# Fox attention and the GLA value product on one TensorE queue: the order of first scores, value blocks and gate logits

**Trace summary.** How to read it: one execution, slowest core, us unless ns; L and a number is a source line. 1 busy time by engine, 2 the same in 40 slices (tenths; PEclk the granted TensorE clock), 3 DMA queues, 4 the chain that set the end, 5 groups by cost and what they waited for, 6 DMA issues and landing times. The chain is left out here.

```text
span 875.5 us, 13964 instructions; the slowest of 8 cores (865.6 to 875.5 us)
## 1 busy us (share of the span) xinstructions
PE 826.8 (94%) x5476; PEld 704.7 (80%) x5476; DVE 557.4 (64%) x1005; ACT 443.5 (51%) x835; POOL 10.7 (1%) x17
## 2 busy tenths in 40 slices
PE   4999999999999999999999899788999999979997
PEld 4867787889989889999999878678999999833332
DVE  4654655569657688998988765477777777450001
ACT  6561432567645466645665634656666665231220
POOL 0100200000000000000000000000000000000000
PEclk9999998999999999999999999898999999968999
DMA  8826511335555156766766567149977677697995
GB/s 264 244 88 114 115 49 49 124 104 172 186 192 170 49 173 191 226 204 203 213 213 212 161 207 218 67 141 315 344 259 233 222 242 222 229 357 237 327 329 186
DMA packets 54865, 171.84 MB, mean 196 GB/s; under 512 B 6880, under 2 KB 15024, under 8 KB 54800
## 3 DMA queue, kind: packets, MB, share of 16 engines
q1 hardware_dynamic: 53744, 167.59, 59.8%
q0 software_dynamic: 1056, 3.36, 2.5%
HBM read 168.29 MB, written 2.64 MB: 195 GB/s over the span
## 5 line engine op out<-in xcount | busy, mean ns | idle before, releaser
L1882 DVE TENSOR_TENSOR w_lo<-raw,w_hi 128x1024 fp32r<-128x1024 f32 x177 | 216.5, 1229 | 21.9 <-ACT w_hi L1394 20.0
L1394 ACT ACTIVATE w_hi<-raw 128x1024 fp32r<-128x1024 f32 x177 | 184.7, 1049 | 53.7 <-PE ps L813 35.3
L737 PE MATMUL ps<-h_x,w_hi 128*128 128x448 f32 (+1 forms) x624 | 196.0, 377 | 6.4 <-DVE h_x L2388 3.8
L739 PE MATMUL ps<-h_x,w_lo 128*128 128x224 f32 (+1 forms) x624 | 163.6, 262 | 0.0
L737 PE MATMUL ps<-a_x,w_hi 128*128 128x448 f32 x448 | 143.0, 378 | 2.9 <-DVE a_x L1915 1.8
L737 PEld LDWEIGHTS ps<-h_x,w_hi 128*128 128x128 f32 x624 | 118.8, 190 | 14.8 <-issue 4.0
L739 PEld LDWEIGHTS ps<-h_x,w_lo 128*128 128x128 f32 x624 | 120.9, 194 | 0.0
L739 PE MATMUL ps<-a_x,w_lo 128*128 128x224 f32 x448 | 117.9, 263 | 0.0
L737 PE MATMUL ps<-mid_x,w_hi 128*128 128x384 f32 x352 | 104.8, 370 | 3.2 <-DVE mid_x L2406 2.2
L737 PEld LDWEIGHTS ps<-a_x,w_hi 128*128 128x128 f32 x448 | 83.9, 187 | 12.0 <-DVE a_x L1915 2.3
L739 PE MATMUL ps<-mid_x,w_lo 128*128 128x192 f32 x352 | 89.6, 255 | 0.0
(11 more groups left out here) (307 smaller groups left out, 1185.4 us busy)
## 6 DMA issues: line engine op xcount, KB each, us to landing
raw<-in_weights SPq DMA_DIRECT2D x195, 512.0 KB, 4.7
raw_more<-in_weights SPq DMA_DIRECT2D x55, 512.0 KB, 8.3
raw_last<-in_weights SPq DMA_DIRECT2D x30, 512.0 KB, 10.8
raw_token<-in_weights SPq DMA_DIRECT2D x16, 512.0 KB, 13.5
raw_hidden<-in_weights SPq DMA_DIRECT2D x9, 512.0 KB, 9.8
rep<-glu_rows SPq DMA_DIRECT2D x28, 99.5 KB, 3.4
band_bias<-bias_rows POOLq DMA_DIRECT2D x1, 1536.0 KB, 18.6
h<-in_x_past SPq DMA_DIRECT2D x2, 576.0 KB, 13.4
```

Source lines behind the costliest of these rows:

```text
L737: mm(ps[:, o % 4, 0:2 * n].rearrange("p (a n) -> p a n", a=2), w_hi[:, t % RING, s], both(k), start=first, stop=False, skip_group_check=True)
L739: return mm(ps[:, o % 4, 0:n], w_lo[:, t % RING, s], x_hi[:, k, c0:c0 + n], start=False, stop=last, skip_group_check=True)
L1394: A_(w_hi[:, t % RING, :], raw_tile(t), ACT.Copy).then_inc(w_hi_ready, 1)
L1882: V.tensor_tensor(w_lo[:, t % RING, :], raw_tile(t), f32(w_hi[:, t % RING, :]), ALU.subtract)\
```

**Old kernel.**

- time, median of 3 runs: 878.33 us (877.75 to 882.38)
- the profiled execution: time, span: 877.24 us, 875.5 us (core 3)
- spans of the 8 cores: 865.6 to 875.5 us
- PE busy, weight loads, DVE, ACT: 94%, 80%, 64%, 51% of the span

**Computes.**

```
proj = rms_norm(h) @ w_in
fq, fk, fv, ff, gq, gk, gv, glr, gr = split(proj)
# Fox: 8 heads of 64
c    = cumsum(log_sigmoid(ff + b_f))
s    = norm(fq) . norm(fk) / 8 + c[t] - c[s]          (causal)
fox  = softmax(s) @ fv
# GLA: 4 heads, keys of 64, values of 128, chunks of 64
g    = log_sigmoid(glr @ w_gate2 + b_gate) / 16       cumulated in each chunk
gla  = (causal q_dec k_dec^T) v + q_dec @ state       state: decayed sums of k_end^T v
h    = h + concat(fox, norm(gla) * silu(gr)) @ w_out
```

**Modification.**

- PE issues the scores of units 0 and 1 (`first_scores`) ahead of the fourth tile of `fox_v`, and no longer behind it; the wait for `bias_rows_ready` moves with them. DVE takes their two row maxima ahead of the four reads of `fox_v`.
- The waits on those reads are split: the first q/k quarter waits for the read of bank 1 alone, the transposes of unit 1 for that of bank 3, the first product with the values for all four.
- The gate logits go to the head of step 17. The blocks of `gla_v` are issued one by one: (tile, block) (0,0) in step 17 behind the transposes, (0,2) and (1,0) in step 19, and, behind the attention, (0,1), (1,2), (1,1), (0,3), (1,3), then tiles 2 and 3 as before. Each waits for what frees its bank.
- ACT's program and, but for the two maxima, DVE's are as before.

```diff
+            def by_token(name, x_hi, x_lo, kc, blocks, n, halves=1, rows=P, ahead_of_last=None):
+
+                tiles = KC // kc
                 for half in range(halves):
+                    for j in range(half * tiles, (half + 1) * tiles):
+                        if ahead_of_last is not None and j == tiles - 1:
+                            ahead_of_last()
+                        wait_tile(TILE0[name] + j)
...
-            by_token("fox_v", a_hi, a_lo, 2, TB, FOX_W)
-
-            pe.wait_ge(bias_rows_ready, 1)
-
...
-                    pe.wait_ge(acc_read, OUT0[name] + j)
+                    pe.wait_ge(acc_read, OUT0[name] + j if j else OUT0["fox_v"] + 1)
...
                 for s in range(FOX_UNITS + PV_STEP + 3):
-                    if s < FOX_UNITS:
+                    if 2 <= s < FOX_UNITS:
...
+                    if s == 17:
+                        gate_logits()
                     if beside(s):
                         product_beside(beside(s))
                     u = s - 2
                     if 0 <= u < FOX_UNITS:
                         rows = ROWS[u // FOX_HEADS]
                         pe.wait_ge(probs, u + 1)
+                        if u == 1:
+
+                            pe.wait_ge(acc_read, OUT0["fox_v"] + 3)
...
                         ins.then_inc(probs_turned, 1)
+                    if s == 17:
+                        gla_v_block(0, 0)
+                    if s == 19:
+                        gla_v_block(0, 2)
+                        gla_v_block(1, 0)
                     u = s - PV_STEP
                     if 0 <= u < FOX_UNITS:
                         g = u // FOX_HEADS
                         pe.wait_ge(turned_copied, u + 1)
+                        if u == 0:
+
+                            pe.wait_ge(acc_read, OUT0["gla_qk"])
...
+            def gate_logits():
+
+                pe.wait_ge(gate_b_in, 16 * 3)
+                pe.wait_ge(probs, FOX_UNITS)
+                for p in range(2):
+                    mm(ps[:, 4 + p, :], w_gate[low, p * P:(p + 1) * P], glr[low, :], start=True, stop=True)\
+                        .then_inc(g_z, 1)
+
+            def gla_v_block(j, b):
+
+                if b == 0:
+                    wait_tile(TILE0["gla_v"] + j)
+                if j == 0:
+                    if b == 0:
+                        pe.wait_ge(acc_read, OUT0["gla_v"])
+                    elif b == 1:
+                        pe.wait_ge(out_scaled, len(QB))
+                    elif b == 2:
+                        pe.wait_ge(turned_copied, FOX_UNITS)
+                    else:
+                        pe.wait_ge(out_lo, len(QB))
+                return token_block("gla_v", a_hi, a_lo, 2, GLA_HEADS * GLA_DV, j, OUT0["gla_v"] + b,
+                                   slice(b * P, (b + 1) * P))
+
+            def first_scores():
+
+                pe.wait_ge(bias_rows_ready, 1)
+                for u in range(2):
+                    fox_scores(u, S_BANK[u]).then_inc(scores, 1)
+
+            by_token("fox_v", a_hi, a_lo, 2, TB, FOX_W, ahead_of_last=first_scores)
             fox_attention()
...
-            for p in range(2):
-                mm(ps[:, 4 + p, :], w_gate[low, p * P:(p + 1) * P], glr[low, :], start=True, stop=True).then_inc(g_z, 1)
-            pe.wait_ge(out_lo, len(QB))
-            by_token("gla_v", a_hi, a_lo, 2, TB, GLA_HEADS * GLA_DV)
+            gla_v_block(0, 1)
+            gla_v_block(1, 2)
+            gla_v_block(1, 1)
+            for j in range(2):
+                gla_v_block(j, 3).then_inc(tile_used, 1)
+            for j in range(2, TILE_N["gla_v"]):
+                for b in range(TB):
+                    ins = gla_v_block(j, b)
+                ins.then_inc(tile_used, 1)
...
-            values("fox_v", lambda b, half: fv[:, b, :], FOX_W, TB)
...
+            fox_max(0)
+            fox_max(1)
+            values("fox_v", lambda b, half: fv[:, b, :], FOX_W, TB)
             fox_attention()
```

More of the change, by code:

```diff
@@ L791, in down_outputs, with token_block @@
                             ins.then_inc(tile_used, 1)
-            def by_token(name, x_hi, x_lo, kc, blocks, n, halves=1, rows=P):
-                t0, o0 = TILE0[name], OUT0[name]
+            def token_block(name, x_hi, x_lo, kc, n, j, o, tb, rows=P):
+                t = TILE0[name] + j
+                for k in range(kc):
+                    c = j * kc % KC + k
+                    s = slice(k * n, (k + 1) * n)
+                    w = (w_hi[:, t % RING, s], w_lo[:, t % RING, s])
+                    acc = ps[0:rows, o % 4, 0:n]
+                    mm(acc, x_hi[:, c, tb], w[0], start=c == 0, stop=False, skip_group_check=True)
+                    mm(acc, x_lo[:, c, tb], w[0], start=False, stop=False, skip_group_check=True)
+                    ins = mm(acc, x_hi[:, c, tb], w[1], start=False, stop=c == KC - 1, skip_group_check=True)
+                return ins
@@ L801, in by_token @@
                         for b in range(blocks):
-                            o = o0 + half * blocks + b
-                            if j == 0:
+                            o = OUT0[name] + half * blocks + b
+                            if j == half * tiles:
                                 wait_bank(o)
[L805 to L814, removed]
+                            ins = token_block(name, x_hi, x_lo, kc, n, j, o, slice(b * rows, (b + 1) * rows), rows)
@@ L1022, in fox_pv @@
                 return ins
-            fox_attention()
[L1027 to L1031, removed]
-            for p in range(2):
-                mm(ps[:, 4 + p, :], w_gate[low, p * P:(p + 1) * P], glr[low, :], start=True, stop=True).then_inc(g_z, 1)
-            pe.wait_ge(out_lo, len(QB))
-            by_token("gla_v", a_hi, a_lo, 2, TB, GLA_HEADS * GLA_DV)
+            low = slice(GLR_AT, GLR_AT + GLA_RANK)
+            def gate_logits():
[23 more added lines that the diff above has]
+            by_token("fox_v", a_hi, a_lo, 2, TB, FOX_W, ahead_of_last=first_scores)
+            fox_attention()
+            gla_v_block(0, 1)
[7 more added lines that the diff above has]
+                ins.then_inc(tile_used, 1)
             for p in range(2):
@@ L2088, in _, with fox_max @@
             V.tensor_tensor(bias_rows[:], ps[0:B_HEADS, 5, 0:3 * P], outside[:], ALU.add).then_inc(bias_rows_ready, 1)
-            values("fox_v", lambda b, half: fv[:, b, :], FOX_W, TB)
+            def fox_max(u):
+                g, hd = u // FOX_HEADS, u % FOX_HEADS
+                rows = ROWS[g]
+                dve.wait_ge(scores, u + 1)
+                V.tensor_reduce(neg_max[0:rows, g, hd:hd + 1], ps[0:rows, S_BANK[u % 3], 0:fox_width(u)], axis=AX.X,
+                                op=ALU.max, negate=True).then_inc(max_ready, 1)
             def fox_attention():
@@ L2096, in fox_attention @@
                         split_lo(TILE0[place[0]] + place[1] + AHEAD)
[L2097 to L2102, removed]
+                    if 2 <= s < FOX_UNITS:
+                        fox_max(s)
                     if place and place[2] == 3:
```

**Outcome.** About level: a run takes 0.27% less time than it did.

The changed kernel takes 876.54 us (median of 20 runs, from 873.65 up) against 878.56 for the kernel before (20 runs, 875.94 to 882.38). The ratio is 0.9973, with a 95% interval from 0.9962 to 0.9984: 1.4 to 3.3 us less. That is clear of the noise and inside the 0.5% that the prediction called no change. The forecast was 876.0 us. The time is met; how far the reasons are is the rest of this text. (A few runs of every kernel lie some per cent higher, the changed kernel's top 946.66 among them; the ratios leave them out, the medians do not.)

A forecast was written before the change was run, and what follows sets the result against it. TensorE's queue, its waits and its clock bound the kernel. Terms: -0.5 + 0.95 = 0.45 us longer at equal clock, clock falls gone, mean -2.6 us; 2.4 taken, 878.33 to 876.0 us, range 872.6 to 880.0.

The forecast's parts named there:

- Edit 1, the wait: End of fox_v: scores moved ahead of the last value tile cut PE's 1.43 us idle to 0.9; 0.5 us less.
- Edit 1, the clock: Behind the end of fox_v: the clock fall on five of eight cores goes, 1.57 us each.
- the first place: End of fox_v, stretch 88 to 96 us: clock fall behind PE's 1.43 us idle, 1.57 us on five cores.
- Edit 2: Drain: value blocks and logits fill 0.85 us idle; output transposes 5.13 us later, gla_v ends 0.9 us earlier, waits covered.
- Edit 3: Sooner gate logits: nobody takes them up; 20.6 us gate chain makes a 1.8 us stall at k_end, passed 0.95 us later.
- Rival B: Second half of k_end: gate chain is in time, -0.9 us in place of +0.95; 874.1 us, chance 0.14.
- The drain's clock: Around the output transposes: 512-column matmuls put between end the clock fall, 3.30 us on each of five cores.
- both falls: Clock falls at the end of fox_v (1.57 us) and in the drain (3.30 us), five cores each, taken as gone.
- Rival D: Drain between logits and block (1,0): clock falls ahead of output transposes, 3.3 us more; 880.5 us, chance 0.09.
- Rival A: At the new stall ahead of k_end's second half: clock falls, about 1.57 us on most cores; 877.6 us, chance 0.20.
- rival C: Drain behind the output transposes: clock still falls on five cores, leaving no stall; 876.6 us, chance 0.13.
- The rule against it: Skill's rule that transposes do not count as busy PE for the clock; makes the stall between k_end transposes worse than its length.

The follow-up runs named there:

- e3: The changed kernel with two DVE memsets and one split of a gla_v tile moved out from ahead of the gate arithmetic; 878.80 us, ratio to before 0.9973.
- e2: The changed kernel with the first two scores back behind the last fox_v tile, so only the drain's blocks and sooner logits remain; 880.62 us, ratio to before 0.9982.
- e4: The changed kernel with the gate logits put behind the output transposes, value blocks left in place; 876.55 us, ratio to before 0.9922.
- e11: The changed kernel with the gate logits between value blocks (0,2) and (1,0) of step 19, still ahead of the output transposes; 876.20 us, one run.
- e8: The changed kernel with two more memsets in DVE's gate chain, PE's order unchanged; 880.59 us, one run.
- e10: The changed kernel unaltered, profiled a third time, beside e9 on the same chip; 877.39 us, ratio to before 0.9973.
- e1: Only the first scores moved ahead of the last fox_v tile, the drain as in the kernel before; 879.07 us, ratio to before 0.9964.
- e6: The changed kernel unaltered, run again on the chip of e5 and e7; 884.33 us, ratio to before 0.9998.
- e5: The kernel of e4 with the third score pair also ahead of the first q/k product; 882.19 us, ratio to before 0.9952.
- e7: The kernel of e4 unaltered, run again on another chip beside e6; 881.75 us, ratio to before 0.9988.
- e9: The kernel of e4 unaltered, run a third time, beside e10 on the same chip; 873.89 us, ratio to before 0.9947.

**Why the prediction was right and wrong.**

**Edit 1, the wait: right, and a little better.** The idle is 0.94 us (0.9 was named), released by DVE. From the last value matmul to the first q/k product it is now 85.99 - 84.67 = 1.32 us, and the two scores add 79.38 - 77.67 - 0.23 = 1.48 in their new place: 2.80 against 3.30 in the earlier trace rows. With the 0.17 us that went this is 0.67. The prediction's own items were 0.45 and 0.17; it then took 0.5. That term was too small by 0.17.

**Edit 1, the clock: right.** No core of the 80 in the ten profiles with the shorter idle (0.94 us, in e3 1.01) fell at the first place; ten of sixteen did where it is 1.43 us (before, e2).

**Edit 2: right in its waits.** The transposes come without idle and, on cores at full clock, 51.17 us behind the second score pair (137.99 - 86.82) against 134.83 - 88.74 = 46.09 on core 4 before, so 5.1 us later (5.13 predicted). Bank waits and the splits cost nothing. Core 4 before:

```profile
134.83 0.65 PE L990 MATMUL ps<-cst,f_o 128*128 128x128 f32 x4 [0.85 <-DVE f_o L2134]
```

**Edit 3: right, near to the digit.** The chain is 20.5 us (20.6), the stall 1.72 (1.8), and the place is passed 0.90 to 0.93 us later at equal clock (0.95). Rival B, chain in time, did not happen; e3 shows what it was worth, 1.95 us, and one way to it: the 1.8 us of DVE work (141.81 - 140.01 in the change) that it takes out from ahead of the gate arithmetic.

**The drain's clock: wrong, and this is the step that failed.** "I take both falls as gone: 1.57 and 3.30 us on five cores each." The first went. The second was replaced by two others, each of which had been put down as a rival. Rival D's place, behind the logits and ahead of the output transposes, fell on cores 1, 2 and 6; its price of 3.3 us was twice too high, the fall measured being 1.6 (87.79, 87.82 and 87.83 us from the second score pair to GLA's first output against 86.22). Rival A's place, behind the stall, fell on 3, 5 and 7, at the 1.6 us it was priced at. So the term was not (5 x 1.57 + 5 x 3.30) / 8 = 3.0 us but that less 6 x 1.6 / 8 = 1.2. With 0.2 for the rest, the mean moves by 1.6 us and not 2.6. The reason given for the drain, that six microseconds of 512-column matmuls are put between, holds in e4, where those blocks alone are put there; that edit 3 puts 1.9 us of logits over 16 rows directly against the last probability transposes entered the prediction only as rival D, with a chance of 0.09. Its only argument against D was that core 3 had held its clock to 137 before, and before no logits stood ahead of that.

**Why the number was still met.** The median moved 2.0 us, with an interval of 1.4 to 3.3 that holds both the forecast's 2.4 and the stretch's 1.6. By the time alone the forecast could not be told from rival C (876.6), or from A on half of its cores. Only the windows of the cores tell. That the median came out 0.5 us from the forecast is in part luck: with the clock's term as measured, the same sum gives 1.6 us less and not 2.4.

**The rule against it.** Core 3 falls at the stall, between transposes and products over 64 rows (0.57 from 162 to 166), as rival A had it, but cores 0 and 4 stand the same 1.72 us between the same instructions and keep 1.00; over the change's three profiles and e2, all with a stall of 1.7 us, 5 of 32 fell there. (Eleven of the 32 had already fallen in the drain, and none of these fell a second time: of the others it is 5 of 21.) The Trainium skill, "TensorE: Matmul & The Clock Gate", section "Part 4: PE-mode transpose", says that a transpose doesn't count as busy PE in the way that other matmuls do. By it most cores should fall behind the stall; with 1.7 us few did in the change's order, and six of eight in e11 and with e8's longer idle. The trace agrees with the direction only.

**What stays open.** Why of two profiles with the same stall one has no fall behind it (e10) and another six (e11) was not settled; nor which property of the logits matters, since e4 and e11 change only the place. It can be their 16 rows beside transposes and 64-column products; but in e4 they stand beside transposes too, behind them, and nothing falls. It can as well be the length of the stretch without a 128x512 matmul: 131.96 - 128.27 = 3.69 us in the change, 140.24 - 137.81 = 2.43 around the logits in e4. No run separates the two. One profile each of e8 and e11 is also little for a share of cores. An order that shortens DVE's chain and puts the logits late at once was not tried; the chain is already in time in e4, so it would be spare.

**What to carry to other kernels.**

When work of one engine is moved ahead of a hand-over, follow what the *other* engine has behind that hand-over: here three blocks and the logits went ahead of the output transposes, and a chain of 20.5 us through DVE and ACT, which starts only with them, became the bound by 1.7 us. "Sooner" for a producer is worth nothing if its consumer stands in program order behind something that was made later; putting the logits behind the transposes gave 3.2 us of the stretch. And when a fall of TensorE's clock is cured, price the places next to which the change puts idle or thin work as new falls, core by core, before counting the old one as gained.

**What the runs showed of the hardware.**

The loss by one fall is nearly a fixed amount wherever it is: 1.57 at the first place, 1.58 to 1.6 in the drain (e3, the change), 1.6 behind the stall; the drain of before and three cores of e1 lose twice that, 3.2 to 3.3. That lets stretches be counted in falls: the eight cores of the change lie at 86.2 or at 87.8 to 87.9 us and nothing between. The one exception of the 13 profiles is core 0 of e8, which lost 2.6 us (90.19 against 87.57): its clock is low for about as long as in the falls of 3.3 us (0.89 from 156 to 160, 0.50 from 160 to 164, 0.75 from 164 to 168), but from a time on at which PE still stands idle, which would account for the difference.

A fall needs no idle. On core 1 of the change PE is busy in all of 132 to 137, and the clock there is 0.66. PE's timeline on that core:

```profile
131.09 1.98 PE L1044 MATMUL ps<-glr,w_gate 16*128 16x512 f32 x4
133.00 0.66 PE L975 MATMUL ps<-cst,f_p 128*128 128x128 f32 x4
133.41 0.63 PE L801 MATMUL ps<-w_hi,a_x 128*128 128x512 f32 x1
...
135.98 2.38 PE L1033 MATMUL ps<-fv,f_pt 128*128 128x64 f32 x16
138.16 0.48 PE L801 MATMUL ps<-w_hi,a_x 128*128 128x512 f32 x1
```

The full matmul behind the four logits and the four transposes takes 0.63 us where it takes 0.48 on core 0, and at 138.16 it is 0.48 again. With the logits right ahead of transposes this was seen on 18 of 48 cores (the change, e2, e3, e6, e8, e10), with value blocks on both sides of them on none of 8 (e11), and with the logits behind the output transposes on none of 32 (e4, e5, e7, e9).
